# Two transformer blocks on one core: RMS norms taken apart by column chunks

**Profiler page.** How to read it: one execution, slowest core, us unless ns; L and a number is a source line. 1 busy time by engine, 2 the same in 40 slices (tenths; PEclk the granted TensorE clock), 3 DMA queues, 4 the chain that set the end, 5 groups by cost and what they waited for, 6 DMA issues and landing times.

```text
span 2937.3 us, 35056 instructions
## 1 busy us (share of the span) xinstructions
PE 2713.9 (92%) x12877; PEld 2259.9 (77%) x12877; DVE 1958.7 (67%) x2076; ACT 1231.9 (42%) x1281; POOL 65.6 (2%) x36
## 2 busy tenths in 40 slices
PE   1499999999699999999987999999989999999997
PEld 1387978788578888888875788888868888888886
DVE  6769788788666666666656556555556777666666
ACT  1145252454344444444434454444444444444443
POOL 0000000112000000000000000000000000000000
PEclk8699999999899999999998999999999999999999
DMA  8676656556466666666644545766545656666664
GB/s 342 247 245 198 221 202 227 186 173 228 159 229 220 216 204 218 215 206 215 216 147 130 157 140 165 217 198 192 190 139 184 193 177 195 190 188 190 186 189 147
DMA packets 268972, 578.53 MB, mean 197 GB/s; under 512 B 19640, under 2 KB 20560, under 8 KB 263376
## 3 DMA queue, kind: packets, MB, share of 16 engines
q1 hardware_dynamic: 268880, 577.27, 61.1%
HBM read 575.11 MB, written 2.10 MB: 197 GB/s over the span
## 4 chain that ended last, share of the span: by engine, by line
PE 84%; DVE 10%; ACT 2%; DMA 2%; issue 1%; SPq 0%; DVEq 0%; POOL 0%; ACTq 0%; POOLq 0%
PE bank L422 25%; PE bank L427 25%; PE bank L423 25%; PE bank L660 5%; DVE acc L1693 3%; PE bank L657 2%; DVE w_lo L412 2%; DVE gd_t L1895 1%; ACT junk L1143 1%; DVE op_a_lo L1594 1%; DMA early<-in_w_ada 1%; PE bank L1015 0%; DMA ada_raw<-in_w_ada 0%; DVE acc_w L1625 0%; DMA raw<-in_w_ff 0%
## 5 line engine op out<-in xcount | busy, mean ns | idle before, releaser
L412 DVE TENSOR_TENSOR w_lo<-raw,w_hi 128x1024 fp32r<-128x1024 f32 x880 | 1076.2, 1229 | 676.9 <-ACT w_hi L407 675.1
L407 ACT ACTIVATE w_hi<-raw 128x1024 fp32r<-128x1024 f32 x880 | 930.9, 1059 | 1240.1 <-PE bank L427 1107.2
L422 PE MATMUL bank<-w_hi,op_a_hi 128*128 128x512 f32 x2272 | 902.6, 397 | 10.1 <-DVE op_a_lo L1594 4.4
L423 PE MATMUL bank<-w_hi,op_a_lo 128*128 128x512 f32 x2272 | 888.8, 391 | 0.0
L427 PE MATMUL bank<-w_lo,op_a_hi 128*128 128x512 f32 x2272 | 611.0, 391 | 9.6 <-DVE w_lo L412 9.4
L422 PEld LDWEIGHTS bank<-w_hi,op_a_hi 128*128 128x128 f32 x2272 | 429.8, 189 | 101.4 <-issue 15.2
L427 PEld LDWEIGHTS bank<-w_lo,op_a_hi 128*128 128x128 f32 x2272 | 427.2, 188 | 103.0 <-DVE w_lo L412 13.9
L423 PEld LDWEIGHTS bank<-w_hi,op_a_lo 128*128 128x128 f32 x2272 | 429.5, 189 | 86.7 <-issue 1.3
L422 PE MATMUL bank<-w_hi,hid_hi 128*128 128x512 f32 x832 | 326.5, 392 | 2.5 <-issue 2.5
L423 PE MATMUL bank<-w_hi,hid_lo 128*128 128x512 f32 x832 | 323.9, 389 | 0.0
L427 PE MATMUL bank<-w_lo,hid_hi 128*128 128x512 f32 x832 | 222.7, 389 | 0.0
(11 more groups left out here) (231 smaller groups left out, 2033.6 us busy)
## 6 DMA issues: line engine op xcount, KB each, us to landing
raw<-in_w_in SPq DMA_DIRECT2D x264, 512.0 KB, 4.6
raw<-in_w_ff SPq DMA_DIRECT2D x256, 512.0 KB, 3.8
raw<-in_ffn_w_up SPq DMA_DIRECT2D x176, 512.0 KB, 4.0
ada_raw<-in_w_ada SPq DMA_DIRECT2D x96, 512.0 KB, 5.6
raw<-in_ffn_w_down SPq DMA_DIRECT2D x88, 512.0 KB, 4.6
early<-in_w_ada SPq DMA_DIRECT2D x32, 1024.0 KB, 13.4
raw<-in_w_out SPq DMA_DIRECT2D x32, 512.0 KB, 5.1
ada_raw_f<-in_w_ada SPq DMA_DIRECT2D x32, 512.0 KB, 4.6
```

The costliest lines, as they stand in the source:

```text
L407: nc.scalar.activation(w_hi[:, gj % RAW], raw[:, j % RAW], ACT.Copy).then_inc(hi_ready, 1)
L412: nc.vector.tensor_tensor(w_lo[:, gj % RAW], raw[:, j % RAW], w_hi[:, gj % RAW].bitcast(F32), ALU.subtract).then_inc(lo_ready, 1)
L422: nc.tensor.matmul(where[:, t], hi(kt + k, tok), w_hi[:, s, k], start=first and k == 0, stop=False)
L423: nc.tensor.matmul(where[:, t], lo(kt + k, tok), w_hi[:, s, k], start=False, stop=False)
```

**Timings so far.**

- median of three runs: 2940.97 us (2934.87 to 2941.55)
- profiled execution: 2939.05 us, span 2937.3 us
- TensorE (matmul) busy: 2713.9 us, 92%
- VectorE busy: 1958.7 us, 67%
- ScalarE busy: 1231.9 us, 42%
- share of TensorE in the chain that ended last: 84%; VectorE 10%, ScalarE 2%, DMA 2%
- one `split_hi` (ScalarE) / one `split_lo` (VectorE), mean: 1059 ns / 1229 ns
- one piece on TensorE in a steady stretch (timeline, 757.66 to 760.38 us): 2.72 us
- TensorE idle behind XN (L1647), four times, the first at the start: 87.5 us in total
- last product of section `ffn2` ends / span ends: about 2921.1 / 2937.3 us
- HBM traffic, mean / highest of 40 slices: 197 / 342 GB/s

**Reference program.**

```python
def rmsnorm(x, w):
    y = x * lax.rsqrt(jnp.mean(x * x, axis=-1, keepdims=True) + EPS)
    return y * w

def first_block(x, ...):
    h = rmsnorm(x, pre_mix_norm) * (1.0 + sc_m) + sh_m
    proj = h @ w_in
    y = concat([hgrn2_group(proj), gdn_group(proj)]) @ w_out
    x = x + gt_m * rmsnorm(y, post_mix_norm)              # seam 1
    h = rmsnorm(x, pre_ffn_norm) * (1.0 + sc_f) + sh_f    # seam 1
    y = jnp.square(jax.nn.relu(h @ w_ff1)) @ w_ff2
    return x + gt_f * rmsnorm(y, post_ffn_norm)           # seam 2

def second_block(h, ...):
    u = rmsnorm(h, norm_mix_g)                            # seam 2
    z = u @ w_in                  # conv branch, banded attention, two gates
    h = h + (g_a * y_a + g_b * y_b) @ w_mix_out
    u2 = rmsnorm(h, norm_ffn_g)                           # seam 3
    up = dwconv3(u2 @ ffn_w_up) + ffn_conv_b
    h = h + (silu(a) * gv) @ ffn_w_down
    return rmsnorm(h, norm_final_g)                       # the end
```

**Change tried.** At seam 1, squares and gate products are done by ScalarE and VectorE chunk by chunk behind the product (`squares`, `times_gate`), partial sums are added by `gather`, and the gate's own column sums come nine steps earlier; the weight pieces of `ffn` that fit the buffers are split before the norm. At seams 2 and 3 rows are transposed unscaled, by quarters; `scaled_hi` and `scaled_lo` make the operand directly from the transposed bank, and the root (`r_two`, `r_three`) is multiplied in where each product's bank is read out. At the end the gain is applied by chunks, and the root in two halves by VectorE and ScalarE, with four stores. Transposes at seam 3 are woven into the last products of `two` and the first of `ffn2`.

```diff
-GT_STEP = STEPS - 2
+GT_STEP = STEPS - 11
@@ ada_steps: w_ada pieces woven into section out
-            + [HG_FIRST + GROUPS * HG_STAGES + k for k in (1, 3, 5, 8, 11, 13, 15)])
+            + [HG_FIRST + GROUPS * HG_STAGES + k for k in (0, 1, 3, 4, 6, 7, 8)])
@@ TensorE
+            def turn_rows(k, q):
+                n = TILE[(f"op{k}", 0, f"t{q}")]
+                units(n, lambda u, o: turned(o, X[:, u % NT, (4 * q + u // NT) * P:(4 * q + u // NT + 1) * P]),
+                      op_lo, 4 * k + q + 1)
             def first_chunk(g, where, k):
...
                 for j in range(KP):
+                    if k == 3 and j == 2:
+                        pe.wait_ge(taken[SECOND_LAST % 2], two_uses(SECOND_LAST) + 1)
+                        turn_rows(3, 3)
                     pe.wait_ge(op_lo, 4 * k + j // 2 + 1)
                     piece(pe, g, j, *of(op_a), PK * j, where, j == 0, j == KP - 1)
...
-            turn_rows("op2", 2)
+            for q in range(2):
+                pe.wait_ge(norm_src, NT + q + 1)
+                turn_rows(2, q)
...  (in the loop over the pieces of section two)
+                if n in (1, 3):
+                    pe.wait_ge(norm_src, NT + 3 + n // 2)
+                    turn_rows(2, 2 + n // 2)
+                if TWO_END.get(n - 2, 0) and SECOND[TWO_END[n - 2]][0] == "mix":
+                    c = SECOND[TWO_END[n - 2]][1]
+                    pe.wait_ge(taken[TWO_END[n - 2] % 2], two_uses(TWO_END[n - 2]) + 1)
+                    turn_rows(3, c)
-            turn_rows("op3", 3)
@@ ScalarE
+            def squares(src, c, into):
+                part = slice(CH * c, CH * (c + 1))
+                if squared[0]:
+                    act.wait_ge(sq_part, squared[0])
+                st.link(f(into[:, 0:CH], src[:, 0, part], ACT.Square, accum_out=parts[:, 0, c:c + 1]))
+                f(into[:, 0:CH], src[:, 1, part], ACT.Square, sq_part, accum_out=parts[:, 1, c:c + 1])
+                squared[0] += 1
+            def root(n):
+                act.wait_ge(sq_ready, n)
+                st.link(f(r_a, sq_sum, ACT.Ln, scale=1.0 / D, bias=eps))
+                f(rstd, r_a, ACT.Exp, rms_raw, scale=-0.5)
+            def scaled_hi(k, q, gain):
+                n = TILE[(f"op{k}", 0, f"t{q}")]
+                take(n)
+                for kt in range(4):
+                    x = 4 * q + kt
+                    ins = f(op_a[0][:, x], flat(n)[:, kt * SEQ:(kt + 1) * SEQ], ACT.Copy, scale=gain[:, x:x + 1])
+                ins.then_inc(op_hi, 1)
...  (seam 1)
-            rms(Y1, junk_y, (taken[0], u[0]), (taken[1], u[1]))
-            rms(X, junk, (norm_src, 1))
+            squares_out(3)
+            root(1)
+            for t in range(NT):
+                act.wait_ge(norm_src, t + 1)
+                st.link(f(junk_y[:], X[:, t], ACT.Square, accum_out=sq_sum[:, t:t + 1]))
...  (seam 2)
-            rms(Y, junk, (taken[0], u[0]), (taken[1], u[1]))
-            rms(X, junk, (norm_src, 2))
-            round_rows(2, GEMM["two"])
+            squares_down(2)
+            squares_down(3)
+            root(2)
+            for q in range(4):
+                scaled_hi(2, q, col("mix2"))
+                squares(X, q, junk_y)
+                if q == 1:
+                    split_hi(act, GEMM["two"], RAW - 1, GEMM["two"], RAW - 1)
+            root(3)
...  (read-out of a bank of section two; section ffn2 likewise with r_three)
-                f(proj2[:, :, CH * c:CH * (c + 1)], pair(k % 2), ACT.Copy, taken[k % 2])
+                act.wait_ge(r_ready, 1)
+                for t in range(NT):
+                    ins = f(proj2[:, t, CH * c:CH * (c + 1)], pair(k % 2)[:, t], ACT.Copy, scale=r_two[:, t:t + 1])
...  (seam 3)
-            rms(X, junk, (taken[0], u[0]), (taken[1], u[1]))
-            round_rows(3, GEMM["ffn2"])
+            squares_mix(SECOND_LAST)
+            scaled_hi(3, 3, col("ffn2"))
             exp_ln_tables()
+            root(4)
@@ VectorE
+            def gather(n):
+                dve.wait_ge(sq_part, 4 * n)
+                v.tensor_reduce(sq_sum, parts, AX.X, ALU.add).then_inc(sq_ready, 1)
+                dve.wait_ge(sq_ready, n)
+            def scaled_lo(k, q, gain):
...  (gain * bank - high part, by scalar_tensor_tensor, four of 256 columns)
+            def times_gate(src, c, gate_):
+                d = src[:, :, CH * c:CH * (c + 1)]
+                st.mark(tt(d, d, gate_[:, CH * c:CH * (c + 1)].unsqueeze(1).to_broadcast([P, NT, CH]), ALU.mult))
...  (operand of seam 1: XN in eight parts; the splits of the next weights leave it)
-                    if q >= 2:
-                        split_lo(dve, g, q - 2, q - 2)
...  (seam 1; residual() is gone)
+            gather(1)
+            times_gate(Y1, 3, acc_w)
+            newton(1)
+            for t in range(NT):
+                v.scalar_tensor_tensor(out=X[:, t], in0=Y1[:, t], scalar=r_n[:, t:t + 1], in1=X0[:, t],
+                                       op0=ALU.mult, op1=ALU.add).then_inc(norm_src, 1)
...  (seam 2)
-            residual(3, Y, acc_f, X, X)
-            operand("op2", 2, 4, col("mix2"), None, GEMM["two"])
+            gather(2)
+            times_down(3)
+            newton(3)
+            residual_quarter(0)
+            residual_quarter(1)
+            for q in range(4):
+                scaled_lo(2, q, col("mix2"))
+                if q < 2:
+                    residual_quarter(2 + q)
+                if q == 1:
+                    for j in (2, 3):
+                        split_lo(dve, GEMM["two"], j, j)
+            gather(3)
+            newton(4, r_two, 1)
...  (seam 3)
-            operand("op3", 3, 5, col("ffn2"), None, GEMM["ffn2"])
+            scaled_lo(3, 3, col("ffn2"))
+            gather(4)
+            newton(5, r_three, 2)
...  (the end; ScalarE does token tile 1 likewise)
-            for t in range(NT):
-                v.scalar_tensor_tensor(out=XN[:, t], in0=X[:, t], scalar=r_n[:, t:t + 1], in1=fin_norm[:],
-                                       op0=ALU.mult, op1=ALU.mult).then_inc(fin["out"], 1)
+            for h in range(2):
+                part = XO[:, 0, D // 2 * h:D // 2 * (h + 1)]
+                v.tensor_scalar(part, part, r_n[:, 0:1], None, ALU.mult).then_inc(fin["out"], 1)
```

More of the change, by code:

```diff
@@ L30 @@
 EARLY = 8
+EARLY_USES = 4
 HEADS = 8
@@ L234, in two_blocks @@
         junk_y = at("junk_y", [D], 149)
+        junk_2 = at("junk_2", [CH], 177)
+        junk_3 = at("junk_3", [CH], 185)
+        XO = at("XO", [NT, D], 189)
         Y1 = at("Y1", [NT, D], 48)
@@ L289, in two_blocks @@
         lb, one_lb, tmp16 = tiny(HEADS), tiny(HEADS), tiny(KT)
-        sq_sum, rstd, r_a, r_ms, r_b, r_n = (tiny(NT) for _ in range(6))
+        sq_sum, rstd, r_a, r_ms, r_b, r_n, r_two, r_three = (tiny(NT) for _ in range(8))
+        parts = tiny(4 * NT).rearrange("p (t c) -> p t c", t=NT)
         eps = tiny(1)
@@ L331, in two_blocks @@
         landed = [sem(f"landed{n}") for n in range(RAW)]
-        early_landed = [sem(f"early_landed{n}") for n in range(EARLY)]
+        ada_landed = [sem(f"ada_landed{n}") for n in range(2)]
+        early_landed = landed[:2] + ada_landed + [sem(f"early_landed{n}") for n in range(4, EARLY)]
         xt_ready = sem("xt_ready")
-        ada_landed = [sem(f"ada_landed{n}") for n in range(2)]
         ada_used = sem("ada_used")
@@ L356, in two_blocks @@
         op_lo = sem("op_lo")
+        sq_part = sem("sq_part")
+        sq_ready = sem("sq_ready")
+        r_ready = sem("r_ready")
         stored = sem("stored")
@@ L371, in two_blocks @@
         f2 = {n: sem("f2_" + n) for n in ("made", "cva", "cvg", "e", "h", "hi", "lo", "sum")}
-        fin = {n: sem("fin_" + n) for n in ("out",)}
+        fin = {n: sem("fin_" + n) for n in ("out", "rest")}
         block = ctx.enter_context(nc.Block())
@@ L629, in _ @@
                     load_w("ffn2", s + 256, g + 256, 2 * c + k, w_piece(w_dn, FF2 // P - 4 + PK * k, CH * c))
-            for t in range(NT):
-                sp.wait_ge(fin["out"], t + 1)
-                sp.dma_start(o_out[:, t], XN[:, t]).then_inc(stored, 16)
-            sp.wait_ge(stored, 16 * NT)
+            for h in range(2):
+                for t, s in ((0, fin["out"]), (1, fin["rest"])):
+                    part = slice(D // 2 * h, D // 2 * (h + 1))
+                    sp.wait_ge(s, h + 1)
+                    sp.dma_start(o_out[:, t, part], XO[:, t, part]).then_inc(stored, 16)
+            sp.wait_ge(stored, 16 * 2 * NT)
         @block.tensor
@@ L682, in _, with turn_normed @@
             column_sums(TILE[("mod", 0, "sc")], acc[:, 1], 2)
[L684 to L690, removed]
+            def turn_normed(q):
+                pe.wait_ge(xn_ready, 3 + q)
+                n = TILE[("op1", 0, f"t{q}")]
+                units(n, lambda u, o: turned(o, XN[:, u % NT, (4 * q + u // NT) * P:(4 * q + u // NT + 1) * P]),
+                      h32_ready, 4 + q + 1)
+            def turn_rows(k, q):
+                n = TILE[(f"op{k}", 0, f"t{q}")]
```

(160 more changed lines are left out.)

39 lines of the change are left out of this document (25 added, 14 removed).

**Forecast.** TensorE was taken to set the time except at three seams and the end, where it waits for a serial norm. Gains of 13 + 16 + 11 + 4 = 44 us, less some 6, gave 2903 us, range 2890 to 2919.

**After the run.** New time over old: 0.9861, so faster.

The changed kernel took 2897.85 us (median; 2893.16 to 2899.38) beside 2937.92 us for the kernel before on the same chip: ratio 0.9861, 95% interval 0.9841 to 0.9881. The profiled execution's span went from 2937.3 to 2896.7 us.

A forecast was written before the change was run, and what follows sets the result against it.

The forecast's parts named there:

- the rival, that splitting the next weights beforehand carries this seam: At seam 1, an experiment's rival: with first splits back inside the operand, the stretch grows by 6 to 11 us.
- Where the lost time was put: At three seams and the end: 36, 35 and 20 us lost until pieces follow every 2.72 us, 16 behind the last product.
- Seam 1: Between `out` and `ffn`: one residual pass, three quarters of squares and gates behind the product, about 23 us instead of 36.
- Seam 2: Between `ffn` and `two`: first product some 12 us after the last, piece 4 costing about 5; about 19 us instead of 35.
- Seam 3: Between `two` and `ffn2`: products go straight on, low split of piece 2 held about 5 us; about 9 us instead of 20.
- The end: Behind the last product: last addition to first store about 6 us instead of 8 to 9, four stores overlap; about 4 us gained.
- The 6 us set aside: Across the kernel: some 6 us taken off the gain for denser loads of w_ada and hooks that delay a split.
- the rival by which every chunk square and gate product falls on TensorE in full: Some twenty squares (1.5 us), sixteen gate or gain products (1.2 us): about 49 us, giving 2950 us; slower had chance 0.03.

**Why the prediction was right, and which terms were off.**

**The cause.** The change takes waiting, not work, off TensorE: it is busy 2713.9 us before and 2713.8 us after, and the span fell from 2937.3 to 2896.7 us. The serial norm between two products became shorter at all four places, by the lengths of the sections: 11 us at each of the seams `out`-`ffn` (seam 1) and `ffn`-`two` (seam 2), 12.6 us at `two`-`ffn2` (seam 3), 3.2 us behind the last product. That the shortened norm does it is shown at the third seam: with this seam alone put back, it took 19.6 us again, the length it had in the kernel before, and the kernel 2908.3 us instead of 2897.9. At the first seam it is read from the trace, where the chain from the last addition to the scaled rows fell from 22.1 to 13.4 us, and the rival, that splitting the next weights beforehand carries this seam, is worth 1.7 us: with those splits put back among the steps that make the next operand, the first product came at the same 23.6 us behind the last one, and at the end of the ninth piece 27.4 us were lost instead of 25.7 (one execution). Going back to the whole norm at this seam wasn't tried.

**Where the lost time was put (right).** The prediction counted 36, 35, 20 and 16 us lost at the four places, of which TensorE's idle ahead of the transposes was only part. Measured to the point where pieces settle, that is follow every 2.72 us, they are 36.3, 34.7, 19.6 and 16.1 us.

**Seam 1 (13 us forecast, 11 to 13 measured).** It counted on one residual pass in place of two and on squares and gates behind the product, and forecast 23 us left. The shortened chain came as it said. In the profiled execution 25.5 us are left, because the first piece of `ffn` ran its low products in 1.91 us instead of 1.07, with a granted clock of 0.55 from 804.2 to 807 us. This comes and goes: in the executions of three other kernels with the same steps at this seam the clock didn't fall there, and 23.9 us are left. Nor does it decide how long the seam is in the end. In those three the ninth piece then waits for its weights, as in the kernel before, and at its end all four show 25.5 to 25.8 us, where the kernel before had 38.5. The forecast left out this wait for weights. ScalarE's split of the ninth piece and TensorE's first product of it, in the kernel with more splits ahead at seam 2:

```profile
823.46 1.06 ACT L416 ACTIVATE w_hi<-raw 128x1024 fp32r<-128x1024 f32 x1 [8.99 <-DMA raw<-in_w_ff]
...
824.66 0.47 PE L431 MATMUL bank<-w_hi,op_a_hi 128*128 128x512 f32 x1 [1.60 <-ACT w_hi L416]
```

This load was issued at 811.40 us, right behind four others (two gate rows and two pieces of w_ada), and took 12.0 us, where such a load takes 3.7 us in the median of that run. Issuing it ahead of those four wasn't tried.

**Seam 2 (16 us forecast, 11.4 to 12.6 measured).** With the root left to the read-out the first product starts 12.9 us after the last (12 forecast). Then ScalarE's work in program order holds piece 4 for 5.0 us (5 forecast): the root that the prediction named is 0.9 us of it, and the last quarter's high part and squares, 2.9 us, stand ahead of the split as well. It forecast 19 us left, and 22.2 are. The step that failed is this term's size: behind the wait TensorE came back at half its clock, 1.9 us that the sum has no term for. The stretches of the changed kernel ahead of the wait, in it and behind it:

```profile
core 0: us, PE busy (x) PEld busy (x) DVE busy (x) ACT busy (x) POOL busy (x), PEclk, DMA share, GB/s
1541.00:1548.00 7.00, 7.00 (x39) 5.88 (x38) 2.70 (x5) 2.91 (x8) 0.00 (x0) 1.00 0.46 151
1548.60:1553.60 5.00, 0.00 (x0) 0.01 (x1) 2.57 (x11) 4.47 (x12) 0.00 (x0) 0.72 0.00 0
1553.60:1557.00 3.40, 3.38 (x8) 2.75 (x9) 3.40 (x4) 2.72 (x3) 0.00 (x0) 0.50 0.28 55
```

A piece's first eight products took 3.55 us there (1553.62 to 1557.17) and 1.90 us in piece 0 of the same seam. Taking the wait away by putting the next five splits (three high, two low) ahead of the root gave back 6.9 us, the 5.0 of the wait and about 1.9 of clock, and a kernel of 2891.3 us. The Trainium skill, PSUM — Partial Sum Buffer, section Engine vs sequencer instructions, says that the queues of ScalarE and VectorE "are strict FIFO"; the trace agrees, as four splits of weights that had landed by 1546.85 us started only at 1552.43 us, behind the root at 1552.00.

**Unscaled transposes are worth little as ordered.** At seam 2 they bring the first product forward by 10.3 us. The wait at piece 4 with the slow products behind it takes 6.9 us of that back, and the later transposes, which now lie between pieces, some 2: with the root applied ahead of the transposes the seam took 23.4 us instead of 22.2, and the whole kernel 2900.4 us, which the runs don't tell from 2897.9. Most of that seam's gain, 34.7 to 23.4 us, comes from squares, gates and residuals by chunks, with the two weight pieces split ahead; these weren't tried one by one. The prediction had the wait and not this division.

**Seam 3 (11 us forecast, 12.5 measured).** Products go on without a pause; the last quarter and the root then hold the low split of piece 2 for 4.3 us (5 forecast), and 7.1 us are left (9 forecast). It charged all four woven transposes to the seam, but three stand among the products of `two`: behind its own seam that section took 590.8 us without them and 593.5 to 595.1 in the four kernels that have them.

**The end (4 us forecast, 3.2 measured).** From last addition to the first result it is 6.2 us instead of 9.2 (6 instead of 8 to 9 forecast). That the four stores overlap, on which the rest of the 4 us stood, hardly shows: the store takes 6.6 us instead of 6.8.

**The 6 us set aside (failed).** Denser loads of w_ada, and chunk work in the streams of ScalarE and VectorE that delays a split, were to cost 6 us; some 2 show. From its first product to its last the section `out` took 106.3 us instead of 105.4, with one wait of 0.53 us for a low split in it, and `two` behind its seam 593.5 instead of 592.3 us, with three transposes woven in. `ffn` behind its ninth piece took 717.1 us in the kernel before and in one with the change (718.8 in the changed kernel's profiled execution, where the clock fell behind a wait of 2.5 us that the other has too), and `ffn2` behind its seam 738.4 us in both kernels. So nothing shows there of the rival by which every chunk square and gate product falls on TensorE in full, 49 us in all. The forecast of 38 us net is near the 40 measured by luck: this term and the too large one at seam 2 offset each other, and 2 of the 40 us lie ahead of the first seam, where executions scatter by 5 us.

**What to carry to other kernels.**

Where the busiest engine waits at a few seams, cut the serial norm by chunks and do what needs only a finished chunk behind the product; the four places here added up to 38 us out of about 107. Then follow the wait: bringing the first product forward by 10 us gained 1, because the next weight's split stood in program order behind the last quarter's work and the second root, and moving five splits gained 7. Measure a seam up to where the pieces have settled, not up to the first product, and look whether weights that weren't loaded ahead come in behind that.

**What the hardware showed.**

After 5.0 us of waiting TensorE's next eight products ran at a granted clock of 0.50, the lower of its two levels, so a wait of 5.0 us at seam 2 cost 6.9. Before the change the waits stood ahead of the transposes, and these ran at 0.58 at the first seam while the products behind them had 1.00: moving a wait in among the products moves the slow clock onto them. At seam 3 the granted clock was still 1.00 in the wait and 0.60 behind it. The same steps don't always meet the same clock: at seam 1 the first product comes 23.6 us behind the last one in all five kernels with the change, and in two of them a part of the first piece ran at the lower clock, which cost 1.6 to 1.8 us up to the point where pieces settle. The Trainium skill, TensorE: Matmul & The Clock Gate, section What's actually happening, puts it as "the default state is throttled, and activity releases the throttle"; the trace agrees at seam 2, with 0.50 behind the idle time and 1.00 from 1541 to 1548 us, where products follow without a gap.

Chunks have a price: a square of 512 columns with its sum took 0.63 and 0.19 us, eight of them 5.8 us in the chain's 0.73 us steps, where two of 2048 columns took 4.0 us (2.01 each). Most of it is paid behind a running product, by an engine that is 43% busy over the span. The root at the read-out makes two instructions of 673 ns out of one of 1005 ns, as each token tile has its own column of scales.
